# The first FFN first in the program, with the memory's keys and values formed inside it

**Profiler page.** How to read it: one execution, slowest core, us unless ns; L and a number is a source line. 1 busy time by engine, 2 the same in 40 slices (tenths; PEclk the granted TensorE clock), 3 DMA queues, 4 the chain that set the end, 5 groups by cost and what they waited for, 6 DMA issues and landing times.

```text
span 2178.2 us, 43064 instructions
## 1 busy us (share of the span) xinstructions
PE 2089.2 (96%) x17509; PEld 1996.6 (92%) x17509; DVE 979.4 (45%) x1340; ACT 708.2 (33%) x917; POOL 345.4 (16%) x301
## 2 busy tenths in 40 slices
PE   6999999989889999999999999999998999999997
PEld 6999999987745899999999999999996689999997
DVE  7333333568874443333354333335532353333344
ACT  5332122421256333322243332224223552322232
POOL 2010011132333210001111100011421130100111
PEclk9999999999999999999999999999999999999998
DMA  5324422321455132332244224225236122223212
GB/s 211 134 82 145 165 88 99 128 70 44 157 181 156 59 140 96 131 131 92 75 143 155 96 97 140 102 75 196 87 104 228 46 78 97 77 87 108 97 60 76
DMA packets 60067, 246.57 MB, mean 113 GB/s; under 512 B 8642, under 2 KB 30538, under 8 KB 42930
## 3 DMA queue, kind: packets, MB, share of 16 engines
q1 hardware_dynamic: 58082, 212.31, 29.1%
q10 hardware_dynamic: 1872, 32.67, 4.1%
HBM read 234.67 MB, written 34.80 MB: 124 GB/s over the span
## 4 chain that ended last, share of the span: by engine, by line
PE 89%; DVE 6%; issue 2%; ACT 1%; SPq 1%; DMA 0%; POOL 0%; ACTq 0%; DVEq 0%; POOLq 0%
PE ps L561 82%; PE ps L773 1%; PE ps L792 1%; DVE wl L1347 1%; PE ps L752 1%; PE ps L760 1%; SPq L402 1%; DVE tkw L1804 1%; DVE xl L1360 1%; DVE a_sc L1873 1%; ACT wh L1055 0%; SPq L393 0%; PE ps L850 0%; PE ps L995 0%; DVE tk L1799 0%
## 5 line engine op out<-in xcount | busy, mean ns | idle before, releaser
L561 PE MATMUL ps<-xh,wh 128*128 128x260 f32 x3296 | 667.6, 284 | 5.1 <-DVE memv L1400 3.6
L561 PE MATMUL ps<-xh,wl 128*128 128x260 f32 x3296 | 666.1, 284 | 0.0
L561 PE MATMUL ps<-xl,wh 128*128 128x260 f32 x3296 | 665.1, 283 | 0.0
L1347 DVE TENSOR_TENSOR wl<-raw,wh 128x2048 fp32r<-128x2048 f32 x181 | 420.8, 2325 | 320.5 <-ACT wh L1055 320.5
L561 PEld LDWEIGHTS ps<-xh,wh 128*128 128x128 f32 x3296 | 511.1, 189 | 5.7 <-DVE memv L1400 3.8
L561 PEld LDWEIGHTS ps<-xh,wl 128*128 128x128 f32 x3296 | 510.1, 189 | 0.0
L561 PEld LDWEIGHTS ps<-xl,wh 128*128 128x128 f32 x3296 | 509.0, 189 | 0.0
L1055 ACT ACTIVATE wh<-raw 128x2048 fp32r<-128x2048 f32 x181 | 345.0, 1906 | 348.8 <-PE ps L561 291.0
L561 PE MATMUL ps<-acth,wh 128*128 128x260 f32 x1600 | 322.8, 283 | 5.9 <-DVE actl L1892 5.3
L561 PE MATMUL ps<-actl,wh 128*128 128x260 f32 x1600 | 323.8, 284 | 0.0
L561 PE MATMUL ps<-acth,wl 128*128 128x260 f32 x1600 | 322.8, 283 | 0.0
(11 more groups left out here) (253 smaller groups left out, 1562.7 us busy)
## 6 DMA issues: line engine op xcount, KB each, us to landing
raw<-in_w_ffn_in SPq DMA_DIRECT2D x88, 1024.0 KB, 4.9
raw<-in_w_ffn_out SPq DMA_DIRECT2D x32, 768.0 KB, 4.3
raw<-in_w_ffn_out SPq DMA_DIRECT2D x32, 640.0 KB, 3.9
raw<-in_w_in_b SPq DMA_DIRECT2D x10, 1024.0 KB, 5.0
raw<-in_w_in_a SPq DMA_DIRECT2D x9, 1024.0 KB, 4.9
out_state<-in_state ACTq DMA_DIRECT2D x8, 1022.0 KB, 6.1
ring_w<-in_kpool SPq DMA_DIRECT2D x48, 128.0 KB, 2.4
raw<-in_w_mem SPq DMA_DIRECT2D x4, 1024.0 KB, 6.9
```

Of the source, the lines that this page charges most:

```text
L561: mm = pe.matmul(o, w(kt), moving, start=(kt == 0 and i == 0), stop=(kt == nk - 1 and i == 2))
L1347: dve.tensor_tensor(wl[:, n % 2, :], raw[:, n % 2, :], wh[:, n % 2, :].bitcast(F32), ALU.subtract)\
```

**Timings so far.**

| what | value |
|---|---|
| median of the runs | 2177.58 us |
| the profiled execution's own time | 2180.17 us |
| its span in the trace | 2178.2 us |
| granted TensorE clock, mean share of full | 0.984 |
| TensorE busy | 2089.2 us (96%) |
| VectorE busy | 979.4 us (45%) |
| ScalarE busy | 708.2 us (33%) |
| GpSimd busy | 345.4 us (16%) |
| chain that ended last, by engine | TensorE 89%, VectorE 6%, issue 2%, ScalarE 1% |

**Computes.**

```python
for i in range(DEPTH):                                   # DEPTH = 2
    yp = yp + 0.5 * swiglu(rmsnorm(yp, ffn_norm[i, 0]), w_ffn_in[i, 0], w_ffn_out[i, 0])
    ys = ys + 0.5 * swiglu(rmsnorm(ys, ffn_norm[i, 0]), w_ffn_in[i, 0], w_ffn_out[i, 0])
    hp, hs = rmsnorm(yp, mix_norm[i]), rmsnorm(ys, mix_norm[i])
    mkv_p = (rmsnorm(mem_prompt, mem_norm[i]) @ w_mem_kv[i])   # keys and values of the memory
    ...
```

**Change tried.** The four memory chunks lose their place at the beginning. The two of layer 0 now stand between the first FFN's first out chunks and its second in chunks, the two of layer 1 between its second in chunks and its second out chunks. x and the first weight chunk are loaded and split in pieces, and x's squares go to eight buffers and are added by VectorE. TensorE multiplies `ones` by itself 24 times at the beginning. The index pages, loaded before between all 16 out chunks of the first FFN, are loaded between eight of its second in chunks and its eight second out chunks. The memory's tiles move to buffers that are unused during the first FFN. The diff, cut to its core:

```diff
@@ chunk_plan
-    for name, count in (("mem", 4), ("ffn0", FFN_CHUNKS), ("in_a", 9), ...
+    for name, count in (("ffn0", FFN_CHUNKS + 4), ("in_a", 9), ...
@@ build
+        squares = placed("squares", [P, KT, T], F32, ACT_AT + 12 * T)
...
+        MEM_AT = [plan["ffn0"] + HALF_TILES[0] + KT, plan["ffn0"] + FT + KT + 2]
+        MEM_BANKS = [2, 3, 6, 7, 0, 1, 2, 3]
@@ SyncE
-            sp.dma_start(raw[:, 0, :], ins["w_mem"][0]).then_inc(w_loaded[0], 16)
-            sp.dma_start(mraw[:, :, :], ins["mem_x"]).then_inc(mem_loaded, 16)
...
+            sp.dma_start(gains[:, :, :], ins["gains"]).then_inc(gains_loaded, 16)
+            x_part(0)
+            sp.dma_start(raw[:, 0, 0:CH // 2], ins["w_ffn_in"][0][:, 0:CH // 2]).then_inc(part_loaded, 16)
+            x_part(1)
+            sp.dma_start(raw[:, 0, CH // 2:CH], ins["w_ffn_in"][0][:, CH // 2:CH]).then_inc(w_loaded[0], 16)
+            x_part(2)
+            x_part(3)
+            sp.dma_start(raw[:, 1, :], ins["w_ffn_in"][1]).then_inc(w_loaded[1], 16)
...
+                    if f == 0 and h == 1:
+                        memory_loads(0)
+                        n += 2
+                    if f == 0 and h == 1:
+                        for m in range(count):
+                            load(n + m, ins["w_ffn_in"][HALF_TILES[0] + m])
+                            ...
+                            if m > 1:
+                                index_pages(m - 2)
+                        memory_loads(1)
@@ TensorE
+                    if f == 0 and h == 0:
+                        in_tile(0, 0, 0, first_parts)
+                        in_tile(0, 1, 2).then_inc(w_used, 1)
+                        chunk_ready(1)
+                        in_tile(1, 0, 4, sums)
+                        pe.wait_ge(rms_read, 1)
+                        in_tile(1, 1, 6).then_inc(w_used, 1)
...
+                        if f == 0:
+                            memory_keys_values(0)
+                            n += 2
+                            pe.wait_ge(mkv_done, 4)
...
+                    if f == 0 and h == 1:
+                        memory_keys_values(1)
+                        n += 2
+                        pe.wait_ge(mkv_done, 6)
...
-            pe.wait_ge(const_loaded, 16 * 4)
-            memory_keys_values()
+            pe.wait_ge(ones_set, 1)
+            for _ in range(24):
+                pe.matmul(ps[:, 5, 0:P], ones[:, :], ones[:, :], start=True, stop=True)
             ffn(0)
@@ ScalarE
+            def first_inputs():
+                def pair(i):
+                    act.wait_ge(y_loaded[i], 16)
+                    for m in (2 * i, 2 * i + 1):
+                        act.activation(xh[:, m, :], y[:, m, :], ACT.Identity, scale=gains[:, 0, m:m + 1]).then_inc(x_head, 1)
+                    for m in (2 * i, 2 * i + 1):
+                        act.activation(squares[:, m, :], y[:, m, :], ACT.Square).then_inc(sq_ready, 1)
+                ...
+                pair(0)
+                act.wait_ge(part_loaded, 16)
+                act.activation(wh[:, 0, 0:CH // 2], raw[:, 0, 0:CH // 2], ACT.Copy).then_inc(part_head, 1)
+                pair(1)
+                act.wait_ge(w_loaded[0], 16)
+                act.activation(wh[:, 0, CH // 2:CH], raw[:, 0, CH // 2:CH], ACT.Copy).then_inc(w_head, 1)
+                pair(2)
+                pair(3)
                 split(1)
+                split(2)
@@ ScalarE, first FFN
+                    if f == 0 and h == 0:
+                        memory_heads(0)
+                        memory_squares()
+                    if f == 0 and h == 1:
+                        split(n + 2)
+                        split(n + 3)
+                        n += 2
@@ VectorE
+                pair(0)
+                ... (part_rest, pair(1), w_rest, pair(2), pair(3))
+                split(1)
+                dve.wait_ge(sq_ready, 2)
+                dve.tensor_tensor(ssum[:, :], squares[:, 0, :], squares[:, 1, :], ALU.add).then_inc(ssum_done, 2)
+                for m in range(2, KT):
+                    ...
+                    dve.tensor_tensor(ssum[:, :], ssum[:, :], squares[:, m, :], ALU.add).then_inc(ssum_done, 1)
+                split(2)
@@ VectorE, first FFN
+                    elif f == 0:
+                        memory_inverse()
+                        memory_take(0, 0)
+                        split(n + 2)
+                        memory_take(0, 1)
+                        split(n + 3)
+                        memory_rests(1)
+                        n += 2
...
+                    if f == 0 and h == 0:
+                        memory_rests(0)
+                        memory_sum()
+                    if f == 0 and h == 1:
+                        memory_take(1, 0)
+                        split(n + 2)
+                        memory_take(1, 1)
+                        split(n + 3)
+                        n += 2
@@ GpSimd
-            sum_squares(0, 0, KT)
             ffn(0)
```

More of the change, by code:

```diff
@@ L69, in chunk_plan @@
     plan, n = {}, 0
-    for name, count in (("mem", 4), ("ffn0", FFN_CHUNKS), ("in_a", 9), ("out_a", 4), ("ffn1", FFN_CHUNKS),
+    for name, count in (("ffn0", FFN_CHUNKS + 4), ("in_a", 9), ("out_a", 4), ("ffn1", FFN_CHUNKS),
                         ("ffn2", FFN_CHUNKS), ("in_b", 10), ("out_b", 2), ("ffn3", FFN_CHUNKS)):
@@ L175, in build, with placed_rows @@
         bits = sb("bits", [P, 3], I32)
[L176 to L179, removed]
+        rows_at = (nc.sbuf_base + 31) // 32 * 32
+        rows_arena = sb("rows_arena", [P, 2 * COLS_A + 768 + 2 * ROWS_A * NSAMP])
+        def placed_rows(name, shape, dt, at):
+            return nc.alloc_sbuf_tensor_at(name, shape, dt, offset=rows_at + 4 * at)
+        scs = placed_rows("scs", [P, COLS_A], F32, 0)
+        work = placed_rows("work", [P, COLS_A], F32, COLS_A)
+        tkw = placed_rows("tkw", [P, 768], F32, 2 * COLS_A)
+        qblk = placed_rows("qblk", [P, 2 * ROWS_A * NSAMP], F32, 2 * COLS_A + 768)
         ring = sb("ring", [P, 2, CH])
@@ L225, in build @@
         OUT_AT = [96, 0]
[L227 to L235, removed]
+        squares = placed("squares", [P, KT, T], F32, ACT_AT + 12 * T)
+        mraw = ring[:, 0, :].rearrange("p (k t) -> p k t", k=KT)
+        msq = ring[:, 1, :].rearrange("p (k t) -> p k t", k=KT)
+        mh = placed_rows("mh", [P, KT, MEM], F32R, 0)
+        ml = placed_rows("ml", [P, KT, MEM], F32R, KT * MEM)
+        mrstd = placed_rows("mrstd", [P, MEM], F32, 2 * KT * MEM)
+        mrtok = placed_rows("mrtok", [P, 2], F32, 2 * KT * MEM + MEM)
+        msum = memv[:, 1, 1, :]
         ps = ctx.enter_context(nc.psum_tensor("ps", [P, 8, 512], F32))
@@ L247, in build @@
         const_loaded = sem("const_loaded"); rope_loaded = sem("rope_loaded")
-        y_loaded = sem("y_loaded"); mem_loaded = sem("mem_loaded")
+        gains_loaded = sem("gains_loaded"); part_loaded = sem("part_loaded")
+        part_head = sem("part_head"); part_rest = sem("part_rest")
+        y_loaded = [sem(f"y_loaded{i}") for i in range(4)]; mem_loaded = sem("mem_loaded")
         pages_loaded = sem("pages_loaded"); ones_set = sem("ones_set")
@@ L409, in _, with x_part @@
         def _(sp):
-            sp.dma_start(raw[:, 0, :], ins["w_mem"][0]).then_inc(w_loaded[0], 16)
-            sp.dma_start(mraw[:, :, :], ins["mem_x"]).then_inc(mem_loaded, 16)
-            for t, src in ((gains[:, :, :], "gains"), (ident[:, :], "ident"), (small[:, :], "small"),
-                           (epsb[:, :], "eps")):
+            def x_part(i):
+                sp.dma_start(y[:, 2 * i:2 * i + 2, :], ins["x"][:, 2 * i:2 * i + 2, :]).then_inc(y_loaded[i], 16)
+            sp.dma_start(gains[:, :, :], ins["gains"]).then_inc(gains_loaded, 16)
[6 more added lines that the diff above has]
+            sp.dma_start(raw[:, 1, :], ins["w_ffn_in"][1]).then_inc(w_loaded[1], 16)
+            for t, src in ((ident[:, :], "ident"), (small[:, :], "small"), (epsb[:, :], "eps")):
                 sp.dma_start(t, ins[src]).then_inc(const_loaded, 16)
-            sp.dma_start(raw[:, 1, :], ins["w_mem"][1]).then_inc(w_loaded[1], 16)
-            sp.dma_start(y[:, :, :], ins["x"]).then_inc(y_loaded, 16)
+            sp.dma_start(mraw, ins["mem_x"]).then_inc(mem_loaded, 16)
             for t, src in ((cosf, "cos"), (sinf, "sin"), (causal, "causal")):
@@ L425, in load, with load_loop @@
                 sp.dma_start(raw[:, n % 2, 0:src.shape[1]], src).then_inc(w_loaded[n % 2], 16)
-            def load_loop(n0, src, first, count, cols):
-                with sp.Fori(0, count // 2) as i:
+            def load_loop(n0, src, first, count, cols, start=0):
+                with sp.Fori(start, count // 2) as i:
                     for b in range(2):
@@ L435, in load_loop, with memory_loads @@
                             .then_inc(w_loaded[(n0 + b) % 2], 16)
+            def memory_loads(layer):
+                for part in range(2):
+                    load(MEM_AT[layer] + part, ins["w_mem"][2 * layer + part])
```

(212 more changed lines are left out.)

**After the run.** Run time went down by 0.62%.

The changed kernel takes 2166.26 us (median of 4 runs, 2163.82 to 2166.57 us) against 2178.78 us (4 runs) for the kernel before: a ratio of 0.9938, 95% interval 0.9925 to 0.9951, or 12.5 us less. The profiled execution has a span of 2164.8 us.

What follows compares the result with a forecast made beforehand. It took the start as bound by what must happen before TensorE can stream, not by TensorE. Chunk two at 39 us plus 27.5 us for the memory gave 66.5 against 75.0 us, 8.5 less: 2169 us, between 2163 and 2174.

Steps and rivals of the forecast that it cites:

- about 29 us of the first 75 were lost: First two FFN chunks, ending at about 75.0 us before: the memory's matmuls are worth 23.0 us, about 29 us are lost.
- ScalarE's work on x sets the pace of the new start: At the start: 2.7 us of ScalarE per pair of x tiles, about 4 us for two weight chunks; x split by 18 us.
- VectorE's split of x would shorten: At the start: VectorE's splits, 1.56 us each while GpSimd adds squares, should shorten since GpSimd drops out; no new size given.
- Two us set aside for matmuls at the slow pace: First two FFN chunks: end at 39 instead of about 37 us, with some matmuls at 0.205 us each.
- 27.5 us for the memory in its new place: Memory chunks inside the FFN: 23.0 us of matmuls at full pace, 1.8 us for their norm, 2.7 us of new stalls.
- the 1.8 us: Memory in its new place: time added for the memory's own norm, 1.8 us.
- 2.7 us: Memory in its new place: new stalls, as 5.8 us memory chunks are short for a weight split behind the last hidden tile.
- The strongest way to slower: Piecewise start holds TensorE slow through both chunks: 16 us more instead of 2; with more stalls about 2185 us; slower 0.05.

**Why the prediction was right, and where its sizes were off.**

The forecast was 2169 us, 8.5 us less than before; it came to 2166.26 us, 12.5 us less than before. The main cause stood in it: TensorE waited at the start for x to be prepared (split into two parts by ScalarE and VectorE), and it now has the first two weight chunks of the first FFN done at 37.0 us instead of 75.0, while only 25.4 us of that are paid back for the memory's products, which now stand inside the FFN. 38.0 - 25.4 = 12.6 us, and the first FFN ends 12.57 us earlier.

Point by point:

- That about 29 us of the first 75 were lost, not worked, and that some of them could be won without removing a matmul: right. The FFN's and the memory's matmuls are as many as before; the changed kernel streams from 16.83 us on, and of its first 37.0 us, which hold 23.0 us of matmuls, 14.0 are still lost.
- That ScalarE's work on x sets the pace of the new start, with x split by 18 us: right from 9.62 us on, and the last two splits end at 17.4 us. Until then the loads set it: the chain that ended last runs through the load of x's second quarter, which lands at 9.60 us, and ScalarE stands 1.0 us for it.
- That VectorE's split of x would shorten because GpSimd drops out: right, and it is about half of the matter. With VectorE adding x's squares in place of GpSimd, in the old order and with nothing else of the change, the split of one of x's eight tiles fell from 1.585 to 0.756 us, the first FFN ended 7.8 us earlier (0.9 of it by a TensorE clock that rose earlier in that trace), and the time fell to a ratio of 0.9973 (0.9962 to 0.9984). The new order alone, with GpSimd still adding, made the first FFN end 5.9 us earlier and took the time to 0.9965 (0.9951 to 0.9978). The two overlap in part: each shortens the same wait, and order, VectorE's additions and the ones together, without the pieces, brought 9.8 us. Loading and splitting x in pieces is worth the remaining 2.8 us. The Trainium skill has the rule behind the stretch: the "GPSIMD Engine Reference", section "1. Specifications", says that GpSimd's SBUF interfaces are shared with VectorE and contend with VectorE instructions that have two SBUF inputs. The split reads y and xh, and the trace agrees: 1.74 us beside GpSimd's additions, 0.72 us without.
- Two us set aside for matmuls at the slow pace, so that chunk two would end at 39 instead of 37 us: mis-sized; the price was nothing. The granted clock was full from the first FFN matmul on, and chunk two ended at 37.0 us. Nor do the 24 multiplications of ones deserve the credit: without them the first 36 matmuls took 0.189 us each, yet in time that was idle anyway, and the first FFN ended at 425.72 against 425.82 us.
- 27.5 us for the memory in its new place: mis-sized by 2.1 us. Its norm's products took 0.43 + 0.34 = 0.8 us, not 1.8, because the 1.8 us were read where they ran at the slow pace, in these rows of the chain of the kernel before:

```profile
19.27 1.19 PE ps L593 x2
20.46 0.64 PE ps L595 x4
```

In the new place TensorE's stalls for the memory were 1.7 us, for the weight split of the memory chunk behind the last hidden tile, as foretold, and 0.6 us until VectorE had taken the values out of their PSUM banks, together 2.3 instead of 2.7 us. With 192 matmuls at 11.23/96 = 0.117 us (they have 256 columns, the FFN's at 0.120 us have 260), 22.5 instead of 23.0 us, this makes 25.6 us, less 0.2 us that the old kernel waited at the same place.
- The strongest way to slower, TensorE at the slow pace through both chunks: did not happen in the changed kernel, and would need it to be slow beyond 16.8 us. Without the ones it was at full pace by 15.1 us. With GpSimd adding in the new order TensorE waited for x up to 19.35 us, ran at the lower clock (0.50) from 18 to 24 us, and 78 matmuls on the path took 1.6 us longer: this way to slower exists, at a tenth of the 16 us.

The two mis-sized terms, 2.0 and 2.1 us, are the whole difference between 8.5 and 12.6 us. Of these 4.1 us, 3.0 came from charging matmuls that would stand in a steady stream, or in idle time, with the slow pace of the old start; the rest is 0.4 us of stalls, 0.5 us for the narrower matmuls and the 0.2 us of the old kernel. Both went the same way, so the forecast was right by its mechanism and not by two errors that cancel.

What stays open: the split of the gain among the parts rests on one trace for each kernel, and differences of TensorE's clock between traces, of 0.9 to 1.6 us, are in it; that the index pages' new place costs or gains anything was not tried by itself, but TensorE waits nowhere in that stretch for a load.

**What to carry to other kernels.**

At the start of a program, look for work with no dependencies that stands in front only because it could: if its engines prepare the first real product at the same time, that product waits, and the same work inside a steady stream costs little more than its bare matmuls (here 25.4 against 22.5 us). Before moving anything, look for an instruction that is twice as long in one stretch as in another: here a helper on GpSimd stretched VectorE's splits, and giving its additions to VectorE, in the old order, brought 6.3 of 12.5 us. Work that fills time in which an engine waits for data, such as warming matmuls, was worth nothing here, because the slower matmuls behind it were not on the path: look first whether they are.

**What the runs showed of the hardware.**

- The stretch hits VectorE more than GpSimd: beside each other, with GpSimd adding in the new order, VectorE's split went from 0.72 to 1.74 us, while GpSimd's addition, shortest 1.29 us, had a median of 1.57 us.
- The multiplications of ones did not keep TensorE's clock up over every pause behind them. In the changed kernel they ended at 9.45 us, TensorE stood for 0.5 us, and the clock stayed at 2.4 GHz. Where x came whole they ended at 8.30 us, TensorE stood for 4.4 us until 12.74 us, and its granted clock was at the lower of its two levels (0.50, that is 1.2 GHz) until about 18 us. Where x came in pieces and GpSimd added, they ended at 8.13 us, TensorE stood for 2.1 us, and the clock was at 0.50 from 12 to 14 us. Stretches of the run with x whole (us, then busy us and count of TensorE, its weight loads, VectorE, ScalarE and GpSimd, granted clock, DMA share, GB/s):

```profile
12.00:14.00 2.00, 1.26 (x6) 1.29 (x7) 1.26 (x2) 2.00 (x5) 0.00 (x0) 0.50 0.93 318
16.00:18.00 2.00, 2.00 (x11) 2.00 (x11) 1.43 (x2) 2.00 (x5) 0.00 (x0) 0.50 1.01 400
18.00:20.00 2.00, 2.00 (x17) 1.92 (x16) 1.29 (x2) 2.00 (x5) 0.00 (x0) 0.96 1.07 436
```

- The Trainium skill's "TensorE: Matmul & The Clock Gate", section "What's actually happening", has the default state throttled and says that activity releases it; these rows and the slow first matmuls of the run without ones agree.
- The granted clock of a stretch can mislead at the very start. Without the ones, the stretch from 12 to 14 us reads a full clock, yet it holds 11 matmuls, as many as the stretch from 16 to 18 us at 0.50 above. The count tells the pace:

```profile
12.00:14.00 2.00, 2.00 (x11) 2.00 (x11) 1.10 (x1) 2.00 (x3) 0.00 (x0) 1.00 1.00 416
14.00:16.00 2.00, 2.00 (x15) 2.00 (x15) 1.65 (x4) 2.00 (x5) 0.00 (x0) 1.00 1.08 408
```
